# A hybrid decoder trunk on eight cores: three stages joined into one program, gate products by halves of the array, and part of the output projection placed at attention's end

## The chip, the cores and the metric

One Trainium2 chip, all 8 of its cores, one launch. The metric is the device time of the slowest core in microseconds, the median over several runs. The engines are named as in the profile: PE is TensorE (matrix products), ACT is ScalarE, DVE is VectorE, POOL is GpSimd, SP is SyncE, which here only starts transfers.

## The reference

One layer: two groups of heads share an input projection and an output projection, then a SwiGLU feed-forward, then gated per-layer inputs.

```python
h = _rmsnorm(x, lw['norm_pre_mix'])
xl, gl, q, k, v = jnp.split(h @ lw['w_in'], SPLITS, axis=-1)
...
r  = sigmoid(einsum('bsni,nij->bsnj', xb, lru_w_a) + lru_b_a)
ig = sigmoid(einsum('bsni,nij->bsnj', xb, lru_w_x) + lru_b_x)
log_a = -8.0 * r * softplus(-lru_L)
a = exp(log_a)
bt = sqrt(-expm1(2.0 * log_a)) * (ig * xc)
_, hs = lax.associative_scan(_lin_combine, (a, bt), axis=1)
lru_out = hs * gelu(gl)
...
w = probs(q1, k1) - lam * probs(q2, k2)
o = rmsnorm(einsum('bhqk,bkhe->bqhe', w, v)) * (1.0 - lam_init)
mix = concatenate([lru_out, att_out], axis=-1) @ lw['w_out']
x = x + _rmsnorm(mix, lw['norm_post_mix'])
...
```

The model has 1024 features, 2048 prompt positions and 8 sample rows with 512 past positions in pages. The recurrence is 512 wide in 8 blocks of 64 (`n`, `i`, `j` above: each block of 64 features has its own 64x64 matrices for the gates r and ig). Attention has 4 heads of two 64-wide query and key pairs. Everything is float32.

## The kernel before, in words

Features lie on the 128 partitions, positions on the free axis. Each core owns 256 prompt positions and one sample row (258 columns), but computes the input projection's recurrence, keys and values for all positions itself. The weights come as 92 chunks of 128x1024. A float32 product is made of three products of rounded parts: `split_hi` (L257, on ScalarE) makes a chunk's rounded part, `split_lo` (L269, VectorE; L275, GpSimd) the remainder, and `products` (L161) issues three matmuls for each block of 128 features. `keep_warm` (L170) issues matmuls whose result nobody reads. The chunks go through 3 raw buffers and 4 slots; `load_chunk` (L252) starts the transfer on SP.

There are three stages, each a function with a block of its own (`nc.Block()`), in which each engine runs a list of instructions; at the end of a block all engines meet.

- `project` (L325): five groups of 410 columns. In each, 12 jobs of 24 matmuls: 4 for the recurrence's input, 4 for keys, 4 for values. In the last group, 8 jobs for the core's own 258 columns (queries and the recurrence's output gate) stand between. Behind each recurrence job come a short convolution (VectorE) and the gates of one block pair: `gate` (L793) multiplies two zero-padded 128x128 matrices, one for r and one for ig, each holding two 64x64 blocks on its diagonal. GpSimd clears that weight tile first (L484) and SP's loads of it wait for that. ScalarE takes tanh of both (L542, L543), then two more functions (L545, L546); the scan itself is on VectorE (L664).
- `attend` (L841): 8 units (4 heads, 2 tiles of 128 queries). Unit by unit TensorE makes scores of 64-row products (L1182), VectorE masks them and finds maxima (L1053), ScalarE takes exponentials (L954), VectorE combines the two softmaxes (L1073), TensorE turns the result (L1192), ScalarE copies it (L961), TensorE multiplies it with the values (L1213). All this is written out by steps: in step s the scores of unit s+1 and the rest of unit s-1 are in work. The sample row's attention over its pages (`sample`, in parts) is placed between, and so are the splits of the first four chunks of the output weights (numbers C_OUT to C_OUT+3). At the end `heads(0)` and `heads(1)` (L1250) turn two heads each; ScalarE (L992) and VectorE (L1127) write them into `mix`, whose first four blocks hold the recurrence's output.
- `feed` (L1310): the output projection as 8 jobs of 24 matmuls over 258 columns (L1612), norms, the feed-forward, and the rest.

The order on each engine is written by hand; waits are on semaphores that count finished instructions.

## Time and profile before

| | us |
|---|---|
| median of 3 runs | 790.61 |
| lowest and highest | 788.6, 790.7 |
| the profiled execution, its own time | 795.83 |
| its span, slowest core (core 4) | 793.5 |
| spans of the eight cores | 778.6 to 793.5 |
| TensorE busy, slowest core | 719.3 (91%) |
| VectorE, ScalarE, GpSimd busy | 495.1, 389.1, 79.9 |

The span runs from a core's first to its last instruction; the time includes 2.3 us around it. Timelines give starts in microseconds from the start of a core's span. A timeline's row puts neighbouring instructions of one kind together, so its length runs from the first one's start to the last one's end. An arrow names the instruction that ended an engine's idle time. On core 0, projection runs to 357 us, attention to 494, feed to the end.

### The profile page before, as it was taken

The page shows a single profiled execution, that of the slowest core. Times are in us where ns is not written, and L with a number is a line of the kernel's source. Part 1 is how long each engine was busy: PE and PEld are TensorE (multiplying, and loading weights), DVE is VectorE, ACT ScalarE, POOL GpSimd, SP SyncE. Part 2 cuts the span into 40 slices and gives each one's busy share as a digit, 9 for nine tenths or more (in the row PEclk, how much of TensorE's full clock was granted, in tenths as well). Part 3 has the DMA queues.
Part 4 walks back from the last instruction along what each step waited for, and adds up shares of the span by engine and source line. Part 5 has one row for each costly group of instructions (what it writes and reads, how often), then busy time and mean ns, then how long its engine had stood idle before and what let it go on. Part 6 is the DMA issues. An engine that isn't in the chain of part 4 may idle for free. (4 is left out here: it accounts for less than half of the span.)

```text
span 793.5 us, 11299 instructions; the slowest of 8 cores (778.6 to 793.5 us)
## 1 busy us (share of the span) xinstructions
PE 719.3 (91%) x4546; PEld 669.9 (84%) x4546; DVE 495.1 (62%) x711; ACT 389.1 (49%) x582; POOL 79.9 (10%) x44
## 2 busy tenths in 40 slices
PE   3998999999999999795579999897999999999891
PEld 1998989999999999794367689876999999999791
DVE  3889956756756855923745685266556565544653
ACT  5587176166166256223454656443454444544561
POOL 0044111021011000014201100002000000000200
PEclk8899999999999999886667888998999999999996
DMA  8800490550450424599600230250556555565324
GB/s 250 283 3 4 68 210 11 67 125 8 82 114 5 71 43 129 105 186 186 246 12 11 97 133 1 83 170 28 171 180 184 185 183 187 186 186 185 109 80 54
DMA packets 32932, 91.67 MB, mean 116 GB/s; under 512 B 4656, under 2 KB 14128, under 8 KB 31856
## 3 DMA queue, kind: packets, MB, share of 16 engines
q1 hardware_dynamic: 32240, 88.85, 43.0%
q0 software_dynamic: 640, 2.10, 1.0%
q8 instruction: 36, 0.59, 0.3%
q14 instruction: 16, 0.13, 0.1%
HBM read 79.23 MB, written 10.53 MB: 113 GB/s over the span
## 5 line engine op out<-in xcount | busy, mean ns | idle before, releaser
L166 PE MATMUL acc<-normed,weights_kept 128*128 128x410 f32 x960 | 193.5, 361 | 2.0 <-POOL weights_kept L278 2.0
L166 PEld LDWEIGHTS acc<-normed,weights_kept 128*128 128x128 f32 x960 | 183.2, 193 | 9.0 <-issue 5.7
L273 DVE TENSOR_TENSOR weights<-weights_raw,weights 128x1024 fp32r<-128x1024 f32 x92 | 112.4, 1225 | 112.0 <-ACT weights L267 111.4
L166 PE MATMUL own_acc<-normed_own,weights 128*128 128x258 f32 x1248 | 154.0, 286 | 4.5 <-POOL normed_own L1388 3.1
L166 PEld LDWEIGHTS own_acc<-normed_own,weights 128*128 128x128 f32 x1248 | 152.5, 192 | 6.6 <-issue 3.2
L166 PE MATMUL acc<-normed,weights 128*128 128x410 f32 (+1 forms) x672 | 121.9, 343 | 10.7 <-DVE normed L626 6.6
L267 ACT ACTIVATE weights<-weights_raw 128x1024 fp32r<-128x1024 f32 x92 | 96.9, 1056 | 70.3 <-PE own_acc L166 61.4
L166 PEld LDWEIGHTS acc<-normed,weights 128*128 128x128 f32 x672 | 117.5, 198 | 14.0 <-issue 8.5
L166 PE MATMUL own_acc<-feed_forward,weights 128*128 128x258 f32 x528 | 63.4, 282 | 0.0
L166 PEld LDWEIGHTS own_acc<-feed_forward,weights 128*128 128x128 f32 x528 | 63.3, 189 | 0.0
L1053 DVE CUSTOM_DVE_ANT_0 scores<-scores_ps,mask 128x1024 f32<-128x1024 f32 x32 | 37.9, 1220 | 30.1 <-PE scores_ps L1182 21.7
L1182 PE MATMUL scores_ps<-keys_split,queries 64*128 64x512 f32 x192 | 35.5, 516 | 14.7 <-DVE chunk_maxima L1053 12.5
L479 POOL TENSOR_TENSOR squares<-squares 128x1640 f32<-128x1640 f32 (+1 forms) x8 | 24.2, 3026 | 186.4 <-ACT squares L507 186.1
L1182 PEld LDWEIGHTS scores_ps<-keys_split,queries 64*128 64x128 f32 x192 | 23.2, 248 | 23.0 <-issue 10.1
L1213 PEld LDWEIGHTS out_ps<-values,weights_T 128*128 128x128 f32 x256 | 37.3, 231 | 3.5 <-issue 3.1
L633 DVE SCALAR_TENSOR_TENSOR convolved<-xl_behind_its_past,small_constants,convolved 128x410 f32<-128x410 f32 x60 | 38.8, 646 | 2.1
L1213 PE MATMUL out_ps<-values,weights_T 128*128 128x128 f32 x256 | 39.8, 320 | 0.2 <-ACT weights_T L961 0.2
L526 ACT ACTIVATE xl_behind_its_past<-acc 128x410 f32<-128x410 f32 x20 | 10.2, 511 | 57.9 <-PE acc L166 57.9
L954 ACT ACTIVATE scores<-scores,minus_maximum 128x2048 f32<-128x2048 f32 x16 | 32.0, 1999 | 12.0 <-DVE minus_maximum L1061 11.9
L620 DVE SCALAR_TENSOR_TENSOR x<-x,small_constants,rstd 128x410 f32<-128x410 f32 x40 | 22.9, 640 | 21.7 <-ACT rstd L513 21.5
L961 ACT ACTIVATE weights_T<-turned 128x512 f32<-128x512 f32 x32 | 18.1, 598 | 29.1 <-PE turned L1192 29.1
L800 PE MATMUL gates<-convolved,gate_weights 128*128 128x410 f32 x80 | 30.8, 508 | 0.5 <-DVEq L645 0.5
(226 smaller groups left out, 813.7 us busy)
## 6 DMA issues: line engine op xcount, KB each, us to landing
weights_raw<-weights SPq DMA_DIRECT2D x92, 512.0 KB, 4.4
x<-x SPq DMA_DIRECT2D x20, 410.0 KB, 14.2
weights_kept_raw<-weights SPq DMA_DIRECT2D x12, 512.0 KB, 13.5
scratch_vT<-v_columns SPq DMA_DIRECT2D x20, 205.0 KB, 7.1
scratch_kT<-k_columns SPq DMA_DIRECT2D x5, 820.0 KB, 13.3
keys<-scratch_kT SPq DMA_DIRECT2D x3, 1024.0 KB, 7.1
values_T<-scratch_vT SPq DMA_DIRECT2D x3, 1024.0 KB, 6.5
rope_tables<-rope SPq DMA_DIRECT2D x5, 410.0 KB, 14.0
```

Of the source, the lines that this page charges most:

```text
L166: ins = nc.tensor.matmul(out, lhs(k, a), rhs(k, b), start=first and k == 0 and i == 0, stop=last and k == n - 1 and i == 2)
L267: nc.scalar.activation(kept_slot(n)[:, 0], raw[n % RAWS][:], ACT.Copy).then_inc(w_hi, 1)
L273: nc.vector.tensor_tensor(w[:, 1], whole, w[:, 0].bitcast(F32), ALU.subtract).then_inc(w_lo, 1)
L479: nc.gpsimd.tensor_tensor(a[:, 0:half], a[:, 0:half], a[:, half:2 * half], ALU.add).then_inc(halved, 1)
L620: ins = V.scalar_tensor_tensor(x[g % 2][:, k], x[g % 2][:, k], gain[:, k:k + 1], rstd[:], ALU.mult, ALU.mult)
L633: link(V.scalar_tensor_tensor(y, xpad[:, c, j:j + G], conv_w[:, c, j:j + 1], y, ALU.mult, ALU.add))
L800: ins = T.matmul(gate_ps[n][:, 0:G], gate_w[:, n, c], xc[:, (LC * g + c) % XC], start=True, stop=True)
L954: A.activation(prob[u % 2][:, c], prob[u % 2][:, c], ACT.Exp, bias=nm[:, u % 2, c:c + 1], scale=QSCALE, accum_out=ls[:, u % 2, c:c + 1]).t ...
L961: A.activation(wT[:, part], wt_ps[n % 2][:], ACT.Copy).then_inc(w_taken, 1)
L1053: V.tensor_tensor_reduce(out=prob[u % 2][:, c, k], in0=s_ps[c][:], in1=mask[:, u % TILES, k], scale=1.0, scalar=-BIG, op0=ALU.add, op1=ALU ...
L1182: ins = T.matmul(s_ps[c][:, 512 * n:512 * n + 512], qq[rows, a, h, t * P:t * P + P], kk[rows, b, half * 1024 + 512 * n:half * 1024 + 512 * ...
L1213: ins = T.matmul(o_ps[:], wT[:, part, j * P:j * P + P], vv[:, t], start=t == 0, stop=t == KEYS - 1)
```

## The change

Four things are changed together.

1. The three stage functions no longer open blocks. Each returns five functions, one for each engine, and one block runs them behind one another, so that no engine meets the others between the stages. In place of the meetings stand waits: TensorE waits for `evacuated` before the first scores, GpSimd for the last projection job before it gathers pages, VectorE for `gl_used` before its first masked operation, SP for `s_pe` before the residual's load, TensorE for `mix_ready` before the output projection. `feed` is given the PSUM banks of attention.
2. The gate weights lose their zeros. One 128x128 tile holds, for each half of the rows, the two 64x64 blocks of r and ig side by side. A gate is two matmuls of 64 rows, one for each half of the array, and ScalarE's tanh becomes four instructions of 64 partitions.
3. For the first four output blocks (`LRU_FIRST`) the recurrence's half, 12 matmuls each, is made at attention's end in place of `keep_warm`. `feed` adds the other 12 to the same banks.
4. In attention, the splits of the first four output chunks move from the start and step 0 to one in each step, VectorE copies the turned values behind the masked operations, the sample's parts move by a step, and the load of the fourth output chunk goes behind that of a later head's keys.

```diff
+LRU_FIRST = 4
...
-        project(...)
-        mix = attend(...)
-        feed(...)
+        stages = [project(...)]
+        mix, banks, attention = attend(...)
+        stages.append(attention)
+        stages.append(feed(..., banks, ..., s_pe, mix_ready))
+        with nc.Block() as block:
+            @block.sync
+            def _(sp):
+                for stage in stages:
+                    stage[0](sp)
...
-    gate_w = room("gate_weights", [P, 2, LC, P])
+    gate_w = room("gate_weights", [P, LC, P])
...
-                sp.wait_ge(gate_clear, 1)
                 for n in range(2):
                     for h in range(2):
-                        sp.dma_start(gate_w[h * HD:h * HD + HD, n, :, h * HD:h * HD + HD],
+                        at = (n ^ h) * HD
+                        sp.dma_start(gate_w[h * HD:h * HD + HD, :, at:at + HD],
                                      io["gate_w"][n, :, h].rearrange("c i j -> i c j")).then_inc(gate_in, 16)
...
-                    A.activation(hs[:, c], gate_ps[1][:, 0:G], ACT.Tanh, bias=half_b[:, LC + c:LC + c + 1], scale=0.5)
-                    link(A.activation(r_tanh[:], gate_ps[0][:, 0:G], ACT.Tanh, bias=half_b[:, c:c + 1], scale=0.5))
+                    for h, (own, other) in enumerate(((slice(0, HD), slice(HD, P)), (slice(HD, P), slice(0, HD)))):
+                        A.activation(hs[own, c], gate_ps[h][other, 0:G], ACT.Tanh, bias=half_b[own, LC + c:LC + c + 1], scale=0.5)
+                        ins = A.activation(r_tanh[own], gate_ps[h][own, 0:G], ACT.Tanh, bias=half_b[own, c:c + 1], scale=0.5)
+                    link(ins)
...
-                    for n in range(2):
-                        ins = T.matmul(gate_ps[n][:, 0:G], gate_w[:, n, c], xc[:, (LC * g + c) % XC], start=True, stop=True)
+                    for h in range(2):
+                        rows = slice(h * HD, h * HD + HD)
+                        ins = T.matmul(gate_ps[h][:, 0:G], gate_w[rows, c], xc[rows, (LC * g + c) % XC], start=True, stop=True)
...
                 load_k(1)
-                load_chunk(sp, C_OUT + 3)
                 load_v(1)
                 for h in range(2, HEADS):
                     load_k(h)
+                    if h == 2:
+                        load_chunk(sp, C_OUT + 3)
                     load_v(h)
...
-                split_hi(act, C_OUT)
-                split_hi(act, C_OUT + 1)
...
-                    if 1 <= s <= 2:
-                        sample(2 * s - 2)
+                    if 2 <= s <= 3:
+                        sample(2 * s - 4)
                     exponentials(s, 1)
-                    if s == 0:
-                        split_hi(act, C_OUT + 2)
-                        split_hi(act, C_OUT + 3)
+                    if s < SLOTS:
+                        split_hi(act, C_OUT + s)
...
                 masked(0, 0, 0)
-                split_lo(dve, C_OUT)
                 masked(0, 0, 1)
-                split_lo(dve, C_OUT + 1)
...
                             combine(s - 1, half)
-                        for v in values_at(2 * s + half):
-                            values_taken(*v)
                         if s + 1 < UNITS:
                             masked(s + 1, half, 0)
                             masked(s + 1, half, 1)
-                    if s == 0:
-                        split_lo(dve, C_OUT + 2)
-                        split_lo(dve, C_OUT + 3)
+                        for v in values_at(2 * s + half):
+                            values_taken(*v)
+                    if 1 <= s <= SLOTS:
+                        split_lo(dve, C_OUT + s - 1)
...
+                def lru_half(d):
+                    if d == 0:
+                        pe.wait_ge(max_done, 4 * UNITS)
+                        pe.wait_ge(lru_lo, 1)
+                    if d == 2:
+                        pe.wait_ge(w_taken, took["w"])
+                    pe.wait_ge(*lo_ready(C_OUT + d))
+                    out = (s_ps[0][:, 512:512 + NOWN], s_ps[1][:, 512:512 + NOWN], wt_ps[0][:, 0:NOWN], wt_ps[1][:, 0:NOWN])[d]
+                    products(nc, out, LC, blocks(C_OUT + d), lambda k, part: mix[:, k, part], last=False)
...
-                keep_warm(nc, wt_ps[0][:, 0:G], ones[:], rope[:, 0], 3)
+                for d in range(LRU_FIRST):
+                    lru_half(d)
                 heads(1)
...
+                pe.wait_ge(mix_ready, 2)
                 for d in range(KD):
                     pe.wait_ge(*lo_ready(C_OUT + d))
                     wait_bank(pe, d)
-                    products(nc, bank(d), KD, blocks(C_OUT + d), lambda k, part: mix[:, k, part]).then_inc(feed_done, 1)
+                    w, at = blocks(C_OUT + d), LC if d < LRU_FIRST else 0
+                    products(nc, bank(d), KD - at, lambda k, part: w(at + k, part), lambda k, part: mix[:, at + k, part], first=at == 0).then_inc(feed_done, 1)
```

ScalarE's order in attention's first steps, before (L954 the exponentials, L950 and L267 the rounded parts of keys and of weight chunks, L961 the turned weights, L974 the sample's pages):

```order
L954 ACTIVATE scores_111,exp_sums<-scores_111,minus_maximum 128x2048
L950 ACTIVATE keys_split<-keys 128x1024
L954 ACTIVATE scores_111,exp_sums<-scores_111,minus_maximum 128x2048
L267 ACTIVATE weights_70<-weights_raw_73 128x1024
L267 ACTIVATE weights_71<-weights_raw_74 128x1024
L950 ACTIVATE keys_split<-keys 128x1024
L954 ACTIVATE scores_112,exp_sums<-scores_112,minus_maximum 128x2048
L961 ACTIVATE weights_T<-turned 128x512 x2
L974 ACTIVATE pages_k_T<-sample_ps 128x512
L954 ACTIVATE scores_112,exp_sums<-scores_112,minus_maximum 128x2048
L961 ACTIVATE weights_T<-turned 128x512 x2
```

And in the changed kernel (L979 the exponentials, L975 and L270 the rounded parts, L986 the turned weights):

```order
L979 ACTIVATE scores_111,exp_sums<-scores_111,minus_maximum 128x2048
L975 ACTIVATE keys_split<-keys 128x1024
L979 ACTIVATE scores_111,exp_sums<-scores_111,minus_maximum 128x2048
L270 ACTIVATE weights_68<-weights_raw_74 128x1024
L975 ACTIVATE keys_split<-keys 128x1024
L979 ACTIVATE scores_112,exp_sums<-scores_112,minus_maximum 128x2048
L986 ACTIVATE weights_T<-turned 128x512 x2
L979 ACTIVATE scores_112,exp_sums<-scores_112,minus_maximum 128x2048
L270 ACTIVATE weights_69<-weights_raw_72 128x1024
L986 ACTIVATE weights_T<-turned 128x512 x2
```

The two splits that stood together behind step 0's exponentials are one there and one behind step 1's, and no sample's page stands in step 1.

TensorE's order from attention's end into the output projection, before (scores_ps, sample_ps and turned are PSUM banks; weights_68 to weights_71 the four slots):

```order
L1213 MATMUL out_ps<-values,weights_T 128x128 x8
L1255 MATMUL scores_ps<-identity,heads_out 128x128 x4
L1304 MATMUL sample_ps<-sample_out,ones 128x4
L173 MATMUL turned<-rope_tables,ones 128x410 x3
L1255 MATMUL scores_ps<-identity,heads_out 128x128 x4
L900 UNCONDITIONAL_BRANCH
L1591 UNCONDITIONAL_BRANCH
L166 MATMUL own_acc<-mixed,weights_68 128x258 x24
L166 MATMUL own_acc<-mixed,weights_69 128x258 x24
```

And in the changed kernel:

```order
L1231 MATMUL out_ps<-values,weights_T 128x128 x8
L1284 MATMUL scores_ps<-identity,heads_out 128x128 x4
L1334 MATMUL sample_ps<-sample_out,ones 128x4
L167 MATMUL scores_ps<-mixed,weights_68 128x258 x12
L167 MATMUL scores_ps<-mixed,weights_69 128x258 x12
L167 MATMUL turned<-mixed,weights_70 128x258 x12
L167 MATMUL turned<-mixed,weights_71 128x258 x12
L1284 MATMUL scores_ps<-identity,heads_out 128x128 x4
L167 MATMUL scores_ps<-mixed,weights_68 128x258 x12
L167 MATMUL scores_ps<-mixed,weights_69 128x258 x12
L167 MATMUL turned<-mixed,weights_70 128x258 x12
L167 MATMUL turned<-mixed,weights_71 128x258 x12
L167 MATMUL scores_ps<-mixed,weights_68 128x258 x24
```

The three keep-warm matmuls are gone, 4 times 12 of the output projection's matmuls stand ahead of the second heads, the two meeting points (branches) are gone, and the first four jobs behind have 12 matmuls left each.

## Rows read from the trace of the kernel before

**Rows 1.** The page: the span and part 1 (slowest core).

```profile
span 793.5 us, 11299 instructions; the slowest of 8 cores (778.6 to 793.5 us)
...
PE 719.3 (91%) x4546; PEld 669.9 (84%) x4546; DVE 495.1 (62%) x711; ACT 389.1 (49%) x582; POOL 79.9 (10%) x44
```

**Rows 2.** Table of windows, core 0: stretch, length, each engine's busy us, PEclk, DMA share, GB/s.

```profile
110.00:200.00 90.00, 90.00 (x458) 85.30 (x457) 58.86 (x80) 51.18 (x72) 14.06 (x6) 1.00 0.36 80
...
330.00:420.00 90.00, 63.39 (x372) 53.46 (x372) 47.74 (x70) 35.89 (x51) 19.93 (x13) 0.83 0.67 148
420.00:500.00 80.00, 72.94 (x549) 62.78 (x548) 51.74 (x107) 45.72 (x81) 6.29 (x3) 0.96 0.21 73
```

**Rows 3.** Timeline of TensorE, second column group: start, length, instruction, xrecords, idle before <-releaser.

```profile
112.10 1.54 PE L800 MATMUL gates<-convolved,gate_weights 128*128 128x410 f32 x4
...
117.99 1.54 PE L800 MATMUL gates<-convolved,gate_weights 128*128 128x410 f32 x4
...
124.24 23.05 PE L166 MATMUL acc<-normed,weights_kept 128*128 128x410 f32 x120
147.13 13.69 PE L166 MATMUL acc<-normed,weights 128*128 128x410 f32 x72
```

**Rows 4.** Timeline of TensorE, attention near 440 us.

```profile
438.39 1.66 PE L1182 MATMUL scores_ps<-keys_split,queries 64*128 64x512 f32 x12
439.98 2.05 PE L1213 MATMUL out_ps<-values,weights_T 128*128 128x128 f32 x16
...
445.37 1.95 PE L1213 MATMUL out_ps<-values,weights_T 128*128 128x128 f32 x16
```

**Rows 5.** Timelines of ScalarE, VectorE and TensorE, first column group.

```profile
44.12 0.60 ACT L542 ACTIVATE states<-gates,half_gate_bias 128x410 f32<-128x410 f32 x1 [0.62 <-PE gates L800]
44.63 0.60 ACT L543 ACTIVATE recurrence_gate<-gates,half_gate_bias 128x410 f32<-128x410 f32 x1
...
50.78 3.91 DVE L273 TENSOR_TENSOR weights_kept<-weights_kept_raw,weights_kept 128x1024 fp32r<-128x1024 f32 x1 [2.31 <-ACT weights_kept L260]
...
76.54 4.78 PE L166 MATMUL acc<-normed,weights_kept 128*128 128x410 f32 x24 [1.99 <-POOL weights_kept L278]
```

**Rows 6.** Timelines of TensorE and VectorE, last column group.

```profile
323.00 6.02 PE L166 MATMUL acc<-normed,weights 128*128 128x258 f32 x48 [2.09 <-DVE weights L273]
...
321.72 2.36 DVE L273 TENSOR_TENSOR weights<-weights_raw,weights 128x1024 fp32r<-128x1024 f32 x2 [0.24 <-DVE states_out L671]
```

**Rows 7.** Timeline of TensorE, attention's first steps.

```profile
358.65 2.58 PE L1182 MATMUL scores_ps<-keys_split,queries 64*128 64x512 f32 x12 [1.93 <-PEq L385]
366.49 2.93 PE L1182 MATMUL scores_ps<-keys_split,queries 64*128 64x512 f32 x12 [5.26 <-DVE chunk_maxima L1053]
...
392.78 1.58 PE L1192 MATMUL turned<-identity,softmax_difference 128*128 128x128 f32 x8 [3.43 <-DVE softmax_difference L1073]
...
404.00 0.63 PE L1222 MATMUL sample_ps<-identity,pages_k 128*128 128x128 f32 x4 [1.32 <-ACT pages_k_T L974]
...
424.45 1.66 PE L1182 MATMUL scores_ps<-keys_split,queries 64*128 64x512 f32 x12 [0.66 <-DVE chunk_maxima L1053]
```

**Rows 8.** Timelines of ScalarE and VectorE, attention's first steps.

```profile
382.47 1.06 ACT L950 ACTIVATE keys_split<-keys 128x1024 fp32r<-128x1024 f32 x1 [8.15 <-DMA keys<-scratch_kT]
...
385.42 1.99 ACT L267 ACTIVATE weights<-weights_raw 128x1024 fp32r<-128x1024 f32 x2
...
386.49 2.36 DVE L273 TENSOR_TENSOR weights<-weights_raw,weights 128x1024 fp32r<-128x1024 f32 x2 [0.22 <-ACT weights L267]
```

**Rows 9.** Timelines of TensorE, ScalarE and VectorE, attention's end.

```profile
488.99 2.31 PE L173 MATMUL turned<-rope_tables,ones 128*128 128x410 f32 x6
...
494.04 23.37 PE L166 MATMUL own_acc<-mixed,weights 128*128 128x258 f32 x192 [2.14 <-PEq L900]
...
492.28 0.67 ACT L992 ACTIVATE mixed<-scores_ps,head_gain 128x512 fp32r<-128x512 f32 x1
...
492.98 0.75 DVE L1127 SCALAR_TENSOR_TENSOR mixed<-scores_ps,head_gain,mixed 128x512 fp32r<-128x512 f32 x1 [0.41 <-ACT mixed L992]
```

2029 lines of the change are left out of this document (1017 added, 1012 removed).

## The prediction

> **What bounds the kernel now.** I read the page's shares first: on the slowest core TensorE is busy 91% of the span and no other engine over 62% [rows 1]. An average over three stages with different limits says little, so next came the table of windows, on core 0 (all rows but the page's are from this core). From 110 to 200 us, inside projection, TensorE has no idle time at all; from 330 to 420 us, where attention starts, it is busy 63.39 of 90 us at a granted clock of 0.83, with VectorE at 47.74 and the DMA engines at 0.67; from 420 to 500 us it is busy 72.94 of 80 [rows 2]. So projection is paid in TensorE time, apart from its first and last group of columns, and attention's start in waits. The timelines then give each wait its releaser; they carry the terms below.
>
> The profiled execution took 795.83 us (span 793.5). It stands 0.7% over the median of the runs, 790.61, and I put the sum on both. A measurement of this kernel can tell some 0.3% from no change, which is 2.4 us.
>
> **Gate pairs.** Before, a gate of one block of the recurrence is two fp32 products of 128 rows, four records. From the start of one gate to the next, with one job of projection between, is 117.99 - 112.10 = 5.89 us; five plain jobs take 147.13 - 124.24 = 22.89, 4.58 each [rows 3]. A gate thus costs 1.31 us of TensorE. After, each of the two products reads 64 rows, one half of the array each, with the same 410 columns and again two records each. What 64-row work costs next to 128-row work is seen in attention: 12 scores of 64 rows by 512 columns take 439.98 - 438.39 = 1.59 us from start to start [rows 4]. At the plain pace of rows 3, 4.58/24 for 410 columns is 0.238 for 512, and 12 of them would be 2.86; two halves at once would be 1.43. So halves do overlap when they alternate, with 0.16 us over; and out_ps right behind scores is busy 2.05 us, behind 128-row work 1.95 [rows 4], 0.10 more. A trip to the 64-row form and back costs about 0.26.
>
> The Trainium skill, TensorEngine Tiling (Array Packing), Tiling Modes, says that changing the tiling mode drains TensorE, which speaks against this edit; by that rule there would be 40 such changes, two around each gate, and the rows agree as far as 0.26 us a trip shows. The same page, Theoretical Speedup, allows up to 2x for a contract dimension of 64; by that each gate would take 0.65 us before the drain, and the term would be the lower bound below.
>
> The gate's records come in the order half 0, half 0, half 1, half 1, so I take it that only the middle pair overlaps: three quarters of 1.31, 0.98, plus 0.26 = 1.24, a gain of 0.07. Bounds: full overlap 0.65 + 0.26 (gain 0.40), none at all 1.31 + 0.26 (loss 0.26). Of 20 gates some 14 lie where TensorE sets the pace, the others in the first and last group, where another engine does. Term: **-0.9 us**, between -5.6 and +3.6.
>
> ScalarE pays. Two tanh of 128x410 become four of 64x410. The two start 44.63 - 44.12 = 0.51 us apart [rows 5]; a shape with the same 410 columns per row I price the same, so +1.02 us per gate. In the second to fourth group of columns TensorE never waits for ScalarE (its 90 of 90 us in rows 2), and the 1.02 lies in slack. In the first group it does not: ScalarE runs tanh, squares and weight splits in a row, having only 0.62 us of slack before the second gate. The split of the kept weights that VectorE waits 2.31 us for comes behind two gates, so 1.02 + 1.02 - 0.62 = 1.4 later; GpSimd's splits and TensorE's wait of 1.99 for them follow [rows 5]. Term: **+1.4**, from 0 (if other slack hides it) to 4 x 1.02 = 4.1. In the last group TensorE waits 2.09 us for a weight split on VectorE that stands right behind the recurrence's states [rows 6], and these wait for the last gate's tanh: **+1.0**, from 0 to 2.0. The lost zero fill and its wait lie in the start-up, far from any wait of TensorE's: nothing.
>
> **No meeting points.** The first costs TensorE 1.93 us ahead of attention's first scores [rows 7]. It will go, but the next waits do not: scores of the first step wait 5.26 us for VectorE's maxima, and the second head's keys arrive only at 382.47, after 8.15 us of ScalarE's waiting [rows 7, 8]. Bytes and their order on SP's queue stay, but that the fourth output chunk is loaded later. Being 1.93 us earlier only makes TensorE wait longer: nothing. The second meeting point is in the last term.
>
> **Attention's order.** Four weight splits leave the start. Before, VectorE's two splits (2.36 us) stand between the maxima and the first softmax difference, and ScalarE's two (1.99) ahead of the second half of the keys [rows 8]; TensorE waits 3.43 us for that difference [rows 7]. Off the path: -2.36. The masked operations go ahead of the values' copies, so two waits for maxima, 0.66 us [rows 7] and a like one of 0.76 a head later, should vanish: -1.42. The splits come back, one each on ScalarE and VectorE in steps 0 to 4: 2.36/2 = 1.18 and 1.99/2 = 1.00 us. Where TensorE sets the step they are free. In the two steps in which the sample's page transposes make it wait for ScalarE (1.32 us before the copy [rows 7]; after, these waits move one step on) I charge ScalarE's 1.00 less 0.1: +1.8. Term: -2.36 - 1.42 + 1.8 = **-2.0**. Bounds: the waits of the sample (two of about 1.3) go too and nothing comes back, -6.4; all four splits add in full, +4 x 2.18 - 2.36 = +6.4.
>
> **The recurrence's half at attention's end.** TensorE goes there from the first pair of heads over six records that keep it warm (2.31 us) to the second pair, waits 2.14 for the meeting point, then projects 192 products in 23.37 us, 0.1217 each [rows 9]. From the warm-up's start, 488.99, to the projection's end that is 494.04 + 23.37 - 488.99 = 28.4. After: 48 products of 258 columns, 5.84; second pair 0.63; then the last mixed columns, which take ScalarE's copy (0.67) and VectorE's 0.75 [rows 9], with hand-over 1.6; then 144 x 0.1217 = 17.53. Together 25.6: **-2.8**. Bounds: 0, if output blocks then wait for their weight splits, since each of the first four jobs now lasts 1.46 us instead of 2.92, against a split of 1.00 on ScalarE and 1.18 on VectorE (they would run into one another only at the fifth job); -3.5 with no hand-over.
>
> **Sum.** -0.9 + 1.4 + 1.0 - 2.0 - 2.8 = -3.3: 795.8 to 792.5 for the profiled execution, **787.3 us** against the median.
>
> **Rivals.**
> 1. The four splits lengthen attention. Where the chain exponentials, difference, turn, copy sets the step and not TensorE, each split's 1.00 and 1.18 us lies in it, in steps 1 to 4. For it: TensorE idles 26.6 of 90 us there [rows 2], and its waits name VectorE and ScalarE. Against it: in the steps after 430 us TensorE waits little (7.06 of 80). The term turns from -2.0 to +6.4: 790.6 - 3.3 + 8.4 = 795.7, **slower**. It decides once more than about half of the 8.7 us added lies on the chain.
> 2. Gate halves overlap wholly: -5.6 for -0.9, so 782.6. For it: scores do. Against: the gate's halves do not alternate.
> 3. Gate halves do not overlap and pay the trip: +3.6 for -0.9, so 791.8, no change that can be told. For it: two passes of one half in a row keep the other half idle.
> 4. The recurrence's half does not pay, since the first output jobs now wait for splits: 790.1, no change. Against: each split is shorter than the 1.46 us of a job.
> That the text does something else than the words say I exclude: the orders printed above show each step.
>
> **How the numbers follow.** Forecast 0.37, rivals 1 to 4: 0.22, 0.16, 0.13, 0.12. The forecast's own range, 784 to 790.5, reaches past the 2.4 us bound at its upper end; I give 0.05 of it to no change, and 0.02 of the fourth rival to slower. Faster (below 788.2): 0.32 + 0.16 = 0.48. Same: 0.05 + 0.13 + 0.10 = 0.28. Slower (over 793.0): 0.22 + 0.02 = 0.24. The range must reach rival 1 (795.7) and rival 2 (782.6); beyond these, unknown sizes in attention (-6.4) take it down to 777 and nothing further is needed above 797.
>
> **What would show it.** Gates: start-to-start of two gates with a job between near 5.8 us if the forecast holds, 5.5 with full overlap, 6.1 with none. First group: TensorE's waits for GpSimd near 77 us grow by 1.4 together. Attention: the first turn of a difference about 2 us earlier; the fourth head's start no later than before. If waits on VectorE or ScalarE in the steps with a split grow by 1 us and more each, rival 1 is right. End: from the first pair's turn to the projection's end 25 to 26 us instead of 28.4. I am wrong if the third to fifth group of columns, which I hold untouched but for the gates, change length by more than 1 us each, or if the feed stage does.

## The result, and the profile after

The changed kernel takes 782.91 us (median of 4 runs, 780.29 to 788.87) against 790.65 for the kernel before (median of 4). The medians are 7.7 us apart, where 3.3 were forecast. The ratio is 0.989, with an interval of 0.986 to 0.993. In some executions the cores of one die end over 1% later than the others at a lower granted clock, as in the one of 788.87 us here; ratios leave these out, and where there are no others (the profiled one of the kernel before, and all on the chip of e11 and e12) cores 0 to 3 alone are compared. A second set of runs on another chip (e5 below) gave 0.991 (0.988 to 0.993). The time lies in the stated range, on the stated side, and the gain is more than twice the forecast's.

The profiled execution took 780.29 us. The page of the changed kernel, slowest core (core 0):

```profile
span 778.2 us, 11307 instructions; the slowest of 8 cores (764.1 to 778.2 us)
...
PE 699.8 (90%) x4540; PEld 645.2 (83%) x4540; DVE 489.4 (63%) x711; ACT 415.4 (53%) x622; POOL 76.9 (10%) x43
```

[rows 1] shows core 4. On core 0 of both executions ScalarE works more than before (415.4 us for 388.5) and the others a little less (TensorE 699.8 for 704.1, VectorE 489.4 for 495.2, GpSimd 76.9 for 80.3). Now the stages, in the order of the prediction, all on core 0.

TensorE's timeline in the second column group:

```profile
108.16 0.96 PE L825 MATMUL gates<-convolved,gate_weights 64*128 64x410 f32 x4
109.05 4.78 PE L167 MATMUL acc<-normed,weights_kept 128*128 128x410 f32 x24
113.76 0.96 PE L825 MATMUL gates<-convolved,gate_weights 64*128 64x410 f32 x4
```

The two 64-row products together fill 0.89 us until the next job (109.05 - 108.16), and from one gate to the next it is 113.76 - 108.16 = 5.60 us, where [rows 3] had 5.89. Against plain jobs of 4.58 a gate now costs 1.02. The single records show how: a gate's four passes start in two pairs, at 108.16 and 108.17 and at 108.61 and 108.62. Before, they started one by one, 0.34 us apart (112.10, 112.44, 112.79 and 113.13 for the first gate of [rows 3]). So it is with all 160 gates of the eight cores: at most 0.04 us within a pair, 0.41 to 0.44 from the second pass to the third.

ScalarE's timeline behind a gate there, before and after:

```profile
102.36 0.61 ACT L542 ACTIVATE states<-gates,half_gate_bias 128x410 f32<-128x410 f32 x1
...
103.58 0.73 ACT L545 ACTIVATE quotient<-recurrence_gate,half_softplus 128x410 f32<-128x410 f32 x1
```

```profile
104.50 0.60 ACT L567 ACTIVATE states<-gates,half_gate_bias 64x410 f32<-64x410 f32 x1
105.11 0.60 ACT L568 ACTIVATE recurrence_gate<-gates,half_gate_bias 64x410 f32<-64x410 f32 x1
105.72 0.60 ACT L567 ACTIVATE states<-gates,half_gate_bias 64x410 f32<-64x410 f32 x1
106.33 0.60 ACT L568 ACTIVATE recurrence_gate<-gates,half_gate_bias 64x410 f32<-64x410 f32 x1
107.06 0.73 ACT L571 ACTIVATE quotient<-recurrence_gate,half_softplus 128x410 f32<-128x410 f32 x1
```

Four tanh instead of two, 0.61 us apart, not 0.51 as in [rows 5]: from the first of them to the next function it is 107.06 - 104.50 = 2.56 us, where it was 103.58 - 102.36 = 1.22. An instruction over 64 partitions is as long (0.60) as one over 128.

TensorE's timeline of the first column group, to the first gate of the second; ahead of it the wait of the kernel before that follows the last row of [rows 5]:

```profile
82.22 4.76 PE L166 MATMUL acc<-normed,weights_kept 128*128 128x410 f32 x24 [0.90 <-POOL weights_kept L278]
```

```profile
48.11 0.96 PE L825 MATMUL gates<-convolved,gate_weights 64*128 64x410 f32 x4
...
55.50 0.96 PE L825 MATMUL gates<-convolved,gate_weights 64*128 64x410 f32 x4 [1.72 <-ACTq L570]
...
78.31 10.81 PE L167 MATMUL acc<-normed,weights_kept 128*128 128x410 f32 x48 [2.23 <-POOL weights_kept L281]
...
102.56 0.96 PE L825 MATMUL gates<-convolved,gate_weights 64*128 64x410 f32 x4
```

The row at 48.11 is the third gate, that at 55.50 the fourth. It waits 1.72 us for ScalarE, because ScalarE must have read the previous gate's banks first. That wait was not there before. The waits for GpSimd's splits, 1.99 us in [rows 5] and 0.90 behind it, are one of 2.23 now.

The last column group, VectorE's timeline, then TensorE's up to attention's first scores:

```profile
312.58 1.23 DVE L276 TENSOR_TENSOR weights<-weights_raw,weights 128x1024 fp32r<-128x1024 f32 x1 [2.86 <-ACT weights L270]
313.73 0.16 DVE L685 TENSOR_TENSOR decay<-decay,small_constants 128x4 f32<-128x4 f32 x1
313.80 1.86 DVE L686 TENSOR_TENSOR states<-states,quotient 128x1640 f32<-128x1640 f32 x1
315.70 3.95 DVE L689 TENSOR_TENSOR_SCAN states<-decay,last_state,states 128x408 f32<-128x408 f32 x4
...
320.49 2.36 DVE L276 TENSOR_TENSOR weights<-weights_raw,weights 128x1024 fp32r<-128x1024 f32 x2 [0.24 <-DVE states_out L696]
```

```profile
321.77 6.01 PE L167 MATMUL acc<-normed,weights 128*128 128x258 f32 x48 [2.09 <-DVE weights L276]
...
356.18 1.66 PE L1200 MATMUL scores_ps<-keys_split,queries 64*128 64x512 f32 x12 [0.66 <-ACT v_columns L560]
```

TensorE's wait for the weight split is 2.09 us, as in [rows 6], and its row stands 1.23 us earlier (321.77 for 323.00). The scores no longer wait for a meeting point: 0.66 us for ScalarE's copy in place of 1.93 [rows 7].

Attention's first steps, TensorE's timeline, then ScalarE's row for the second head's keys:

```profile
365.61 2.93 PE L1200 MATMUL scores_ps<-keys_split,queries 64*128 64x512 f32 x12 [7.77 <-DVE chunk_maxima L1074]
...
386.76 2.93 PE L1200 MATMUL scores_ps<-keys_split,queries 64*128 64x512 f32 x12 [4.61 <-POOL keys_split L955]
389.62 1.97 PE L1210 MATMUL turned<-identity,softmax_difference 128*128 128x128 f32 x8
...
405.59 0.63 PE L1240 MATMUL sample_ps<-identity,pages_k 128*128 128x128 f32 x4 [2.26 <-ACT pages_k_T L999]
...
414.03 0.63 PE L1240 MATMUL sample_ps<-identity,pages_k 128*128 128x128 f32 x4 [1.84 <-ACT pages_k_T L999]
```

```profile
383.21 1.06 ACT L975 ACTIVATE keys_split<-keys 128x1024 fp32r<-128x1024 f32 x1 [9.77 <-DMA keys<-scratch_kT]
```

The second scores wait longer than in [rows 7] (7.77 us for 5.26). The scores of the next head wait 4.61 us for the second half of a split that begins when the keys have arrived (383.21, and 382.47 in [rows 8]). Behind them the first difference is turned at 389.62, 2.86 us after those scores. Before, that was 6.4 us, from the row below to 392.78 [rows 7]:

```profile
386.42 2.93 PE L1182 MATMUL scores_ps<-keys_split,queries 64*128 64x512 f32 x12 [2.72 <-DVE chunk_maxima L1053]
```

Then the sample's parts wait, 2.26 and 1.84 us.

Attention's end and the output projection, TensorE's timeline:

```profile
490.18 0.60 PE L1284 MATMUL scores_ps<-identity,heads_out 128*128 128x128 f32 x4
...
490.75 3.13 PE L167 MATMUL scores_ps<-mixed,weights 128*128 128x258 f32 x24
493.72 3.04 PE L167 MATMUL turned<-mixed,weights 128*128 128x258 f32 x24
496.60 0.60 PE L1284 MATMUL scores_ps<-identity,heads_out 128*128 128x128 f32 x4
498.76 3.15 PE L167 MATMUL scores_ps<-mixed,weights 128*128 128x258 f32 x24 [1.56 <-DVE mixed L1148]
...
504.66 11.73 PE L167 MATMUL scores_ps<-mixed,weights 128*128 128x258 f32 x96
517.61 0.70 PE L1624 MATMUL out_ps<-squares_own_summed,ones 128*128 128x258 f32 x2 [1.21 <-DVEq L1549]
```

From the first heads' turn to the norm's first sum it is 517.61 - 490.18 = 27.4 us. Before, it was 517.96 - 488.41 = 29.6:

```profile
488.41 0.60 PE L1255 MATMUL scores_ps<-identity,heads_out 128*128 128x128 f32 x4
...
517.96 0.70 PE L1598 MATMUL own_norm_sums<-squares_own_summed,ones 128*128 128x258 f32 x2 [0.56 <-DVEq L1522]
```

On core 0 this sum comes only 0.35 us earlier than before, as the second head's keys come late on this core. In the mean over the cores (before: cores 0 to 3) it comes 7.2 us earlier, 511.9 for 519.1. So the length of a stretch, or a mean over the cores, tells more here than the time at which one core gets somewhere.

### The profile page after: what moved, and what is told of

It reads as the page before. It is cut to its first block, busy times and chain, and to the rows that moved or that the text cites. A ratio compares the mean times of both kernels' runs of the same rounds, so it can differ in the third digit from the quotient of the medians.

```text
span 778.2 us, 11307 instructions; the slowest of 8 cores (764.1 to 778.2 us)
## 1 busy us (share of the span) xinstructions
PE 699.8 (90%) x4540; PEld 645.2 (83%) x4540; DVE 489.4 (63%) x711; ACT 415.4 (53%) x622; POOL 76.9 (10%) x43
## 4 chain that ended last, share of the span: by engine, by line
PE 66%; DVE 14%; ACT 8%; DMA 7%; issue 3%; POOL 1%; SPq 1%; POOLq 0%; ACTq 0%; DVEq 0%
PE acc L167 26%; PE scores_ps L167 19%; PE turned L167 10%; DMA keys<-scratch_kT 3%; DMA x<-x 3%; PE scores_ps L1200 3%; PE out_ps L1231 3%; DVE scores L1074 2%; PE gates L825 2%; PE turned L1210 2%; DVE x L645 1%; DVE weights L276 1%; DVE normed L651 1%; DVE states L689 1%; ACT recurrence_gate L568 1%
## 5 line engine op out<-in xcount | busy, mean ns | idle before, releaser
L167 PEld LDWEIGHTS acc<-normed,weights_kept 128*128 128x128 f32 x960 | 179.6, 190 | 14.4 <-issue 5.6
L167 PE MATMUL acc<-normed,weights_kept 128*128 128x410 f32 x960 | 188.3, 355 | 2.4 <-POOL weights_kept L281 2.2
L270 ACT ACTIVATE weights<-weights_raw 128x1024 fp32r<-128x1024 f32 x92 | 97.1, 1057 | 69.5 <-PE scores_ps L167 42.6
L167 PE MATMUL scores_ps<-normed_own,weights 128*128 128x258 f32 x768 | 93.2, 282 | 0.0
L167 PEld LDWEIGHTS scores_ps<-normed_own,weights 128*128 128x128 f32 x768 | 92.5, 189 | 0.0
L167 PE MATMUL turned<-normed_own,weights 128*128 128x258 f32 x480 | 61.9, 287 | 4.0 <-POOL normed_own L1417 2.7
L167 PEld LDWEIGHTS turned<-normed_own,weights 128*128 128x128 f32 x480 | 59.6, 193 | 6.2 <-issue 3.2
L167 PE MATMUL scores_ps<-feed_forward,weights 128*128 128x258 f32 x396 | 47.8, 282 | 0.0
L167 PEld LDWEIGHTS scores_ps<-feed_forward,weights 128*128 128x128 f32 x396 | 47.6, 189 | 0.0
L1200 PEld LDWEIGHTS scores_ps<-keys_split,queries 64*128 64x128 f32 x192 | 21.8, 236 | 27.5 <-issue 11.2
L979 ACT ACTIVATE scores<-scores,minus_maximum 128x2048 f32<-128x2048 f32 x16 | 32.0, 2000 | 14.1 <-DVE minus_maximum L1082 14.1
L1231 PEld LDWEIGHTS out_ps<-values,weights_T 128*128 128x128 f32 x256 | 32.5, 205 | 3.9 <-issue 3.4
L1231 PE MATMUL out_ps<-values,weights_T 128*128 128x128 f32 x256 | 34.9, 292 | 0.2 <-ACT weights_T L986 0.2
```

The lines of the kernel that those rows point to most:

```text
L167: ins = nc.tensor.matmul(out, lhs(k, a), rhs(k, b), start=first and k == 0 and i == 0, stop=last and k == n - 1 and i == 2)
L270: nc.scalar.activation(kept_slot(n)[:, 0], raw[n % RAWS][:], ACT.Copy).then_inc(w_hi, 1)
L979: A.activation(prob[u % 2][:, c], prob[u % 2][:, c], ACT.Exp, bias=nm[:, u % 2, c:c + 1], scale=QSCALE, accum_out=ls[:, u % 2, c:c + 1]).t ...
L1200: ins = T.matmul(s_ps[c][:, 512 * n:512 * n + 512], qq[rows, a, h, t * P:t * P + P], kk[rows, b, half * 1024 + 512 * n:half * 1024 + 512 * ...
L1231: ins = T.matmul(o_ps, wT[:, part, j * P:j * P + P], vv[:, t], start=t == 0, stop=t == KEYS - 1)
```

## The experiments

Each was timed in five rounds beside the kernel before on the same chip. Chips differ by some us, so ratios to the kernel before are compared. A ratio's interval is given in brackets.

### One part undone (e1 to e4), and the changed kernel as control (e5)

e1, whole gates:

```diff
-                for h, (own, other) in enumerate(...):
-                    A.activation(hs[own, c], gate_ps[h][other, 0:G], ACT.Tanh, ...)
-                    ins = A.activation(r_tanh[own], gate_ps[h][own, 0:G], ACT.Tanh, ...)
+                A.activation(hs[:, c], gate_ps[1][:, 0:G], ACT.Tanh, ...)
+                link(A.activation(r_tanh[:], gate_ps[0][:, 0:G], ACT.Tanh, ...))
...
-                    ins = T.matmul(gate_ps[h][:, 0:G], gate_w[rows, c], xc[rows, (LC * g + c) % XC], start=True, stop=True)
+                    ins = T.matmul(gate_ps[n][:, 0:G], gate_w[:, n, c], xc[:, (LC * g + c) % XC], start=True, stop=True)
```

> The changed kernel with only the gates undone (128-row products, two tanh). Theory A (each part worth what its own stage shows): start to start of two gates with a job between goes back from 5.60 to 5.88 us, TensorE's waits for ScalarE ahead of the fourth gate (1.72 in the first column group) vanish, the last gate comes about 1 us later, and this 1 us reaches the end only in part, since attention's second step waits for the keys from memory anyway: 0 to 1.2 us slower than the changed kernel, 782.9 to 784.1 us. Rival B (the gates are most of the gain): 4 us and more slower, 787 us or over.

Ratio 0.995 [0.992, 0.999]. TensorE's timeline, first group and the second's first gates:

```profile
54.32 1.54 PE L823 MATMUL gates<-convolved,gate_weights 128*128 128x410 f32 x4
...
76.56 10.80 PE L167 MATMUL acc<-normed,weights_kept 128*128 128x410 f32 x48 [2.00 <-POOL weights_kept L281]
...
100.71 1.54 PE L823 MATMUL gates<-convolved,gate_weights 128*128 128x410 f32 x4
...
106.59 1.54 PE L823 MATMUL gates<-convolved,gate_weights 128*128 128x410 f32 x4
```

The gates are 5.88 us apart again, the fourth gate (54.32) waits for nothing, and the second group begins at 100.71 instead of 102.56. So the first group alone loses 1.85 us by the gate pairs, and the other groups win it back and more. By the ratios e1 is 3.5 to 4.7 us slower than the changed kernel's two measurements, which is nearer to rival B than to theory A, but the intervals overlap. e7 below tries the gates alone.

e2, no half at attention's end:

```diff
-LRU_FIRST = 4
+LRU_FIRST = 0
...
-            for d in range(LRU_FIRST):
-                lru_half(d)
+            keep_warm(nc, wt_ps[0][:, 0:G], ones[:], rope[:, 0], 3)
```

> The changed kernel with the recurrence's half not placed at attention's end, and the keep-warm products back. Theory A: from the first heads' turn to the first norm sums 29.5 us instead of 27.3, and the whole 2.2 us slower than the changed kernel, 785.1 us. Rival B (one program lets the projection run up to the heads without a loss, so the half buys nothing): within 0.5 us of the changed kernel, and 27.5 to 28 us from heads to norm sums.

Ratio 0.994 [0.990, 0.998]. TensorE's timeline at attention's end:

```profile
490.84 0.60 PE L1284 MATMUL scores_ps<-identity,heads_out 128*128 128x128 f32 x4
...
491.42 2.31 PE L174 MATMUL turned<-rope_tables,ones 128*128 128x410 f32 x6
493.70 0.63 PE L1284 MATMUL scores_ps<-identity,heads_out 128*128 128x128 f32 x4
496.21 6.05 PE L167 MATMUL scores_ps<-mixed,weights 128*128 128x258 f32 x48 [1.89 <-DVE mixed L1148]
...
520.18 0.70 PE L1623 MATMUL out_ps<-squares_own_summed,ones 128*128 128x258 f32 x2 [0.55 <-DVEq L1548]
```

520.18 - 490.84 = 29.3 us, though there is no meeting point in it; the second part of the output projection waits for VectorE's last mixed columns anyway (1.89 us). The half is worth 1.9 us here, and 2.3 in the mean over the eight cores (29.5 for 27.2). Theory A's figure came, rival B's 27.5 to 28 us did not.

e3, attention's old order:

```diff
+            split_hi(act, C_OUT)
+            split_hi(act, C_OUT + 1)
             for s in range(UNITS):
...
-                if s < SLOTS:
-                    split_hi(act, C_OUT + s)
+                if s == 0:
+                    split_hi(act, C_OUT + 2)
+                    split_hi(act, C_OUT + 3)
```

and likewise for VectorE, the sample's parts, the values' copies and the chunk's load.

> The changed kernel with attention's old order (four weight splits at its start, values copied ahead of the masked operations, the sample's parts a step earlier). Theory A: from the scores that wait for the second head's keys to the last scores 76.5 us again instead of 70.6 to 75.0, from the last scores to the heads 27 instead of 28.3, together about 2.5 us slower than the changed kernel, 785.4 us. Rival B (the order is worth nothing, attention ends with the keys' arrival and the clock): within 0.8 us of it. Rival C (the splits in the steps cost more than they save): faster than the changed kernel.

Ratio 0.995 [0.990, 1.000]. The size is near theory A's, but the interval doesn't part it from rival B; rival C's faster kernel did not come. From the scores that wait for the keys to the last ones it is 74.4 us in the mean over the cores, not 76.5, and from there to the heads 26.2.

e4, a block for each stage:

```diff
-        with nc.Block() as block:
-            @block.sync
-            def _(sp):
-                for stage in stages:
-                    stage[0](sp)
+        for stage in stages:
+            with nc.Block() as block:
+                block.sync(stage[0])
...
```

> The changed kernel with a block for each stage again, so that all engines meet between them; the explicit waits stay. Theory A: attention's first scores 1.3 us later, which the wait for the second head's keys takes up in part, the output projection's second part about 0.5 us later: 0.5 to 1.8 us slower, 783.4 to 784.7 us. Rival B (the pages' and keys' transfers start earlier without a meeting point and the rest of attention follows them): 3 us and more slower, and the second head's keys arrive 3 us later.

Ratio 0.992 [0.990, 0.994]. The changed kernel had 0.989 and 0.991, with intervals that overlap this one, so theory A's 0.5 to 1.8 us can be neither shown nor excluded. Rival B's 3 us and more were not seen, though the intervals reach that far. SP starts the transfer of the second head's keys no later than in the changed kernel (356.0 and 356.2 us in the mean over the cores); ScalarE begins to split them 2.3 us later (381.9 and 379.7), with up to 10 us between the cores of either. From the heads' turn to the norm's sum it is 27.8 us in that mean, 0.6 more than without the meeting point.

> The changed kernel itself, unaltered, so that the four undone versions and the next one have a control with as many runs. Theory A: the ratio to the kernel before that was measured first, 0.989, comes again, within 0.003. Rival B (its first four runs were lucky draws of the cores' spread): 0.992 to 0.995, no better than the versions with one part undone.

Ratio 0.991 [0.988, 0.993]: the gain comes again. The four versions with one part undone all lose something or nothing against it (0.995, 0.994, 0.995, 0.992), but their intervals overlap with the control's, and their chip was another one. They rank the parts (gates, order and half each about 0.3 to 0.6%, meeting points least) and don't measure them. So each part was tried alone as well.

### One part alone (e7, e8, e10)

e7 is the kernel before with e1's edit the other way round, e8 the kernel before with e3's, e10 the changed kernel with e1's and e3's edits both, which leaves the recurrence's half and the joined stages.

> The kernel before with the gate pairs alone. Theory A (the gates are the largest part: the two halves run at once, 5.60 us from gate to gate instead of 5.88, and what the projection ends earlier is passed on to the keys' transfer): the first column group 2 us longer, the four behind it 1.0 to 1.2 us shorter each, the last gate 2 us earlier, the whole 2 to 4 us faster than the kernel before, ratio 0.995 to 0.9975. Rival B (attention's start waits for memory anyway, so the gain ends there): within 1 us of the kernel before.

> The kernel before with attention's new order alone. Theory A (worth little: what the start gives, the later sample parts and the longer tail take): 0 to 1.5 us faster than the kernel before, ratio 0.998 to 1.000. Rival B (the forecast's 2.0 us): ratio 0.9975 or lower. From the last scores to the heads 28.3 us instead of 27.

> The changed kernel with whole gates and attention's old order, so that the recurrence's half at attention's end and the joined stages are all that is left of the change. Theory A (the half 2.2 us by the heads' stretch, the joined stages 0.5): 2 to 4 us faster than the kernel before, ratio 0.995 to 0.9975; with the gates alone and the order alone it adds up to the whole change. Rival B (the joined stages let the transfers start earlier and carry most of the gain): ratio below 0.993, and the second head's keys earlier than with the kernel before by 2 us and more.

| | ratio to the kernel before | interval | of 790 us |
|---|---|---|---|
| e7, gate pairs alone | 0.9977 | 0.9955 to 0.9998 | -1.8 |
| e8, attention's order alone | 0.9976 | 0.9953 to 0.9999 | -1.9 |
| e10, half and joined stages | 0.9967 | 0.9947 to 0.9987 | -2.6 |
| the three together | | | -6.3 |
| the whole change, twice | 0.9891, 0.9907 | 0.986 to 0.993 | -8.6, -7.3 |

All three ran on one chip. The parts make up the change within its uncertainty; the 1 to 2 us left over are smaller than the intervals allow to assign. The mean span over the cores, which varies less than the slowest core's, leaves nothing over: e7 gains 2.2 us in it, e8 2.6 and e10 3.7, each with a standard error of 0.7, together 8.5, and e5 gains 7.2 with an error of 0.9.

e7's 0.9977 lies just outside theory A's range, and its interval holds both theories. Its first column group is 1.8 us longer, near what was expected, but the last gate comes only 0.8 us earlier in the mean over the cores, not 2. e8's 0.9976 lies between theory A (0.998 and more) and rival B (0.9975 and less), and its interval holds both. For e10 theory A held and rival B fell: the interval lies above 0.993, and the second head's keys come no earlier (ScalarE begins to split them at 385.88 on core 0, before at 382.47). e8's TensorE timeline shows the gain as the changed kernel does:

```profile
386.76 2.93 PE L1177 MATMUL scores_ps<-keys_split,queries 64*128 64x512 f32 x12 [5.21 <-POOL keys_split L931]
389.62 1.80 PE L1187 MATMUL turned<-identity,softmax_difference 128*128 128x128 f32 x8
```

2.86 us from the scores that wait for the keys to the first difference's turn, 6.4 before.

### What each core's end hangs on (e6, e9)

The cores of this execution of the changed kernel end up to 14 us apart (764.1 to 778.2; in e5's profiled execution 773.4 to 777.3). Up to the first scores they run within 3 us (353.2 to 356.2); the scores that wait for the second head's keys start anywhere from 378 to 387 us. e6 moves bytes from ahead of those keys:

```diff
-            load_chunk(sp, C_OUT)
             sp.wait_ge(k_out, 16 * GROUPS)
...
-            for n in range(C_OUT + 1, C_OUT + RAWS):
-                load_chunk(sp, n)
...
             load_k(1)
+            for n in range(C_OUT, C_OUT + RAWS):
+                load_chunk(sp, n)
             load_v(1)
...
-                if s < SLOTS:
-                    split_hi(act, C_OUT + s)
+                if 1 <= s <= SLOTS:
+                    split_hi(act, C_OUT + s - 1)
```

and VectorE's splits a step later as well.

> The changed kernel with the first three output weight chunks (1.5 MB) loaded behind the second head's keys instead of ahead of them, and their splits one step later in attention. Theory A (each core's end hangs on when the second head's keys arrive, and these wait behind the bytes ahead of them in the queue): at some 200 GB/s the keys arrive 5 to 7 us earlier in the mean over the cores (now 383 us, with 378 to 387 over the cores), the scores that wait for them as well, and the whole is 3 to 6 us faster than the changed kernel. Rival B (the first scores and maxima set the pace, not the keys): the mask arrives earlier too, but the end moves by less than 1 us. Rival C (the chunks now come late): ScalarE waits for them in steps 1 to 3 and the whole is slower.

Ratio 0.986 [0.983, 0.989], on one chip with e5: 774.91 us by the median (six runs, 771.50 to 776.85), 778.58 for the changed kernel (six runs, 776.67 to 779.77), 784.85 for the kernel before. TensorE's and ScalarE's timelines of core 0:

```profile
357.84 2.82 PE L1199 MATMUL scores_ps<-keys_split,queries 64*128 64x512 f32 x12 [2.67 <-DVE chunk_maxima L1073]
...
375.17 2.93 PE L1199 MATMUL scores_ps<-keys_split,queries 64*128 64x512 f32 x12 [4.02 <-POOL keys_split L954]
```

```profile
371.63 1.06 ACT L974 ACTIVATE keys_split<-keys 128x1024 fp32r<-128x1024 f32 x1 [6.08 <-DMA keys<-scratch_kT]
```

The keys are there at 371.63 instead of 383.21, and the scores that wait for them at 375.17 instead of 386.76. Over the eight cores those scores start at 371.5 to 379.3 us. The masks come earlier too: VectorE's first masked operation, which waited for its mask until 363.09, starts at 355.31 and waits for TensorE's scores, and the second scores wait 2.67 us instead of 7.77. The table of windows for the same 30 us, the changed kernel and then e6 (the columns of [rows 2]):

```profile
360.00:390.00 30.00, 14.88 (x66) 10.23 (x67) 14.43 (x28) 8.88 (x9) 8.60 (x7) 0.65 0.80 210
```

```profile
360.00:390.00 30.00, 21.66 (x140) 16.21 (x136) 23.42 (x42) 15.77 (x19) 8.08 (x5) 0.81 0.81 232
```

TensorE is busy 21.66 us instead of 14.88 and the granted clock is 0.81 of full in the mean of this stretch instead of 0.65. So theory A held, with a part of rival B in it: mask and keys both waited for the chunks. The arrival does not fix a core's end alone: with e6 the cores still end 12.5 us apart (759.8 to 772.3). The Trainium skill, DMA: Bandwidth & Descriptors, Queues, rings and completion order, says that on each DMA engine descriptors are consumed in ring order; the trace agrees: SP started the keys' transfer at 357.05 us with the chunks ahead of it and at 354.40 without them, and they came 26 and 17 us later.

e9 goes one step further on top of e6, the gathers of the sample's value pages behind the second head's splits on GpSimd:

```diff
-            for j in range(PAGES):
-                pool.indirect_dma_start(pages_v[:, j], ...).then_inc(pv_in, 16)
             for h in range(1, HEADS):
                 for half in range(2):
                     keys_lo(h, half)
+                if h == 1:
+                    for j in range(PAGES):
+                        pool.indirect_dma_start(pages_v[:, j], ...).then_inc(pv_in, 16)
```

> The version with the keys ahead of the output weights, and also the gathers of the sample's value pages (1 MB, needed only at attention's end) behind the second head's keys. Theory A (bytes ahead of the keys set their arrival): the scores that wait for the keys come 2 to 5 us earlier than the mean of 376.3 us there, and the ratio to the kernel before falls from 0.986 to 0.979 to 0.984. Rival B (with the chunks gone the first steps' own work, some 4.3 to 5.4 us a half, sets the pace): the same time as there, within 1 us.

Ratio 0.984 [0.982, 0.987] on another chip: not told apart from e6's 0.986. The scores that wait for the keys start at 377 to 383 us there, not earlier than in e6. Theory A missed for these bytes; the cause stays open.

### Gate pairs where they pay (e11, with e12 as control)

e11 is e6 with whole gates in the first column group alone; the whole weights lie in a raw buffer that is free until then.

```diff
+                if g == 0:
+                    A.activation(hs[:, c], gate_ps[1][:, 0:G], ACT.Tanh, ...)
+                    ins = A.activation(r_tanh[:], gate_ps[0][:, 0:G], ACT.Tanh, ...)
+                else:
...
+                    if g == 0:
+                        ins = T.matmul(gate_ps[h][:, 0:G], gate_whole[:, h, c], xc[:, (LC * g + c) % XC], start=True, stop=True)
+                    else:
```

> The version with the keys ahead of the output weights, with whole gates (two products of 128 rows, two tanh) in the first column group alone and gate pairs in the other four. Theory A (ScalarE's two more tanh per gate are on the path in the first group and nowhere else): the second group's first gate at 100.4 us instead of 102.4, the last gate 2 us earlier, at 294.8, and the whole 1.5 to 2 us faster than that version on the same chip. Rival B (the start of attention waits for memory, so what the projection gains is lost there): the last gate 2 us earlier, the whole within 0.5 us.

> The version with the keys ahead of the output weights once more, as the control of the one before on the same chip: ratio to the kernel before within 0.003 of 0.986.

The mean span of cores 0 to 3 over 8 runs is 773.3 us with e11, 774.6 with e12 and 785.4 with the kernel before (11 runs), with standard errors of about 1 us. e12's ratio is 0.986, as expected. TensorE's timeline of e11, first group and the second's first gate:

```profile
54.55 1.54 PE L834 MATMUL gates<-convolved,weights_raw 128*128 128x410 f32 x4
...
100.67 0.96 PE L836 MATMUL gates<-convolved,gate_weights 64*128 64x410 f32 x4
```

The fourth gate's wait is gone and the second group begins at 100.67 (102.3 in e12 on the same core), and the last group's last gate at 295.8 (297.7). The 2 us of the first group are shown; whether they reach the end is not settled, as 1.3 us with errors of 1 us each is no difference.

## Why the prediction came out as it did

**The gates: the term that was wrong.** The forecast priced them at +1.5 us in all (-0.9 on TensorE, +1.4 in the first group, +1.0 in the last). Alone they gave -1.8. Three steps of it:

- "I take it that only the middle pair overlaps": wrong. The four passes start in two pairs, so two are always at work, and the passes overlap in full. The records do not say to which half a pass belongs. A gate costs 1.02 us over a plain job, near the lower bound (0.65 + 0.26) and not 1.24. Rival 2's mechanism is what happened, with a higher price on top of the overlapped 0.65: 1.02 - 0.65 = 0.37 instead of 0.26. Not all of that is the trip to the 64-row form and back, as part of it lies between the pairs (0.44 us, where single passes before were 0.34 apart). The Trainium skill, TensorEngine Tiling (Array Packing), allows up to 2x (Theoretical Speedup). The trace agrees: 1.31 us became 1.02. The same page says that a change of mode drains TensorE (Tiling Modes); the trace does not part this drain from the rest of the 0.37. The gain is 0.29 us a gate.
- ScalarE's price was 1.02 us a gate, and measured 1.34 (2.56 - 1.22), since the four tanh also start further apart. In the first group the forecast's +1.4 is 1.85 (e1). The size is near, but the path was another, so that is luck. The prediction led the delay through the kept weights' splits into longer waits for GpSimd. These did not grow by 1.4: 2.23 us now, 2.00 in e1, 1.99 and 0.90 in the kernel before. In their place stands a wait that the prediction had not named, 1.72 us ahead of the fourth gate: the next gate's products wait until ScalarE has read the previous gate's two banks. In the second group it can be seen too (1.07 us ahead of the fourth gate on core 0; none on core 2), though the prediction held ScalarE's time there for slack.
- The +1.0 in the last group did not come. The states there don't hang on the last tanh: ahead of them on VectorE stands a weight split (312.58) that waits 2.86 us for ScalarE, and ScalarE's split stands behind a copy that waits 2.85 us for TensorE's own job. The longer tanh lie in that slack, and the 2.09 us wait is the same.

So 20 gates give back at most 20 x 0.29 = 5.8 us on TensorE, and the first and second group take most of it again. From the first gate of a group to that of the next, on core 0, it is 65.98 us for 63.75 in the first group, 60.33 for 60.32 in the second, 59.13 for 60.24 in the third and 59.19 for 60.32 in the fourth. The prediction called itself wrong if the third to fifth group changed by more than 1 us but for the gates; they change by 1.1 us, and four gates of 0.28 are all of it. That is also why e7 and e11 show small numbers for a mechanism that works in full.

**The meeting points:** nothing was forecast for the first, and e4 shows nothing that can be told (0.992 against 0.989 and 0.991). But the reason given, that an earlier start only makes TensorE wait longer, holds only in part. On core 0 the keys came no earlier. Over the cores their arrival spreads by 9 us, and where the projection ends earlier the transfers start earlier as well: SP starts the keys' at 354.2 to 357.1 us, before at 356.9 to 358.9 (cores 0 to 3). As e4 starts them no later, that comes from the projection and not from the meeting point. What it is worth at the end is open.

**Attention's order:** forecast -2.0, e8 alone -1.9, with an interval from -3.7 to -0.1. The 2.36 us of VectorE's splits left the path and 1.1 us more with them (6.4 to 2.86). What takes it back is not what the forecast charged. Its 1.8 us were for the waits around the sample's parts. On core 0 TensorE's four waits for them are 7.06 us together (2.26, 1.84, 1.26 and 1.70) and were 6.59 (1.26, 1.32, 2.26 and 1.75), so 0.5 more. The two waits for maxima (-1.42) did go, but four of 0.34 or 0.35 us for the values' copies, which VectorE now makes later, bring 1.4 back. And attention's tail, from the last scores to the heads, is 28.3 us where it was 27.0 in the mean over the cores (before: cores 0 to 3), since one part of the sample moved into it. The prediction had no term for that. So the size agrees, but by terms that missed in both directions: that is luck in part, and the kept traces do not show where all of the 1.9 us lies.

**The recurrence's half:** forecast -2.8, and right in its own terms. The 48 products took 5.85 us as worked out, the hand-over 1.56, and from the first of them to the projection's end it is 504.66 + 11.73 - 490.75 = 25.6 us, as forecast, for 28.4. From heads to norm sum it is 2.1 us (29.6 to 27.4), and e10 gave 2.6 for the half and the joined stages. What was missed is behind: the norm's sum waits 1.21 us for VectorE (0.56 before), because the output projection's jobs now end faster than VectorE adds the squares.

**The feed stage,** which the prediction held untouched, takes 260.6 us on core 0 from the norm's first sum on, 264.8 before. But in the kernel before alone it takes from 260.0 to 264.8 us on cores 0 to 3, so no change can be told.

**Rival 1** (the four splits lengthen attention by 6 us) did not happen: e8, which holds these splits and the rest of the new order and nothing else of the change, is not slower. **Rival 3** fell by the 5.60 us from gate to gate, and **rival 4** by e2's longer way from heads to norm sum.

The sum was -3.3: -0.9 + 2.4 for the gates and -4.8 for the rest. With the gates at the -1.8 that e7 measured, the same sum is -6.6, close to what the parts give together (-6.3). e7's interval, -3.6 to -0.2 us, leaves the +1.5 out, so the gates' term is the one that the runs show to be wrong.

## What to carry to other kernels

- Two products that each fill half the array's rows can run at once even if the program has one behind the other. Here that left 1.02 us of a gate's 1.31, a third of a microsecond above half. Splitting a product by rows here also split what reads it: four reads of 64 partitions took 2.56 us, two of 128 took 1.22. Price the reader first, in the stage where it is on the path.
- When cores of one program end far apart, look for the first wait on memory that differs between them and at the bytes ahead of it in its queue. Moving 1.5 MB that were not needed yet gave about half as much again as the four edits together (0.991 to 0.986 on one chip).

## What the runs showed that I had not expected

- Reading 64 partitions of a bank costs ScalarE 0.60 us for 410 columns, as 128 partitions do. That was priced; that the next one starts 0.61 us later instead of 0.51 was not.
- The spread over the cores: 14 us within one execution of the changed kernel, of which 8.7 are there when the scores that wait for one 1 MB transfer start. The core with the earliest, 378.0 us, ended at 764.1; the one with the latest, 386.8, at 778.2. It is no fixed link: another core started them at 378.1 and ended at 770.8.
